# Reordering the two-score-set attentions of a four-layer transformer kernel

## The diff under test

The attention stages lose their `lag` of 2. In the mLSTM, TensorE turns unit i-1 in step i and multiplies the values of unit i-2. VectorE makes the probabilities of unit i in step i, behind that step's fill. ScalarE takes the exponentials ahead of the rounding of the step's chunks. GpSimd's lower parts (`on_pool`) begin one stage later, so that VectorE makes those of the four K chunks emitted in the mLSTM's slots. The difference attention has an order written out by hand.

```diff
--- before.py
+++ after.py
@@ -458,7 +458,7 @@
 
             dual = kind in ("mlstm", "difference")
             alone = all(len(un["heads"]) == 1 for un in units) if not dual else False
-            stage("attention", att=kind, units=units, alone=alone, u0=number("att", len(units)), bufs=2, lag=2,
+            stage("attention", att=kind, units=units, alone=alone, u0=number("att", len(units)), bufs=2,
                   sc=[banks[i] for i in (0, 1, 6, 7)] if dual else bank_pairs[0], pt=[banks[2]] if dual else bank_pairs[1],
                   ob=[banks[3]] if dual else banks[6:8], **more)
 
@@ -519,11 +519,11 @@
             H = enroll(residual_part(wo, o, 0, 0))
             K = memory_units(0, b, M[7])
             H += enroll(residual_part(wo, o, 0, 1))
-            on_pool[0] = True
             attention("mlstm", [head(ft[:, 6 + h, :], ft[:, 10 + h, :], 0, P, vt[:, :, 512 + h * P:512 + (h + 1) * P],
                                      ft[:, 18 + h, :], h=h) for h in range(4)],
                       fill={"pre": (M[7] + 1, M[7] + 1, 2), 0: (H[1] + 1, M[7] + 1, 2), 1: (K[1], K[0]), 2: (K[2], K[1]), 3: (K[3], K[2]), 4: (K[3] + 1, K[3])},
-                      tanh={6: M[7] + 1})
+                      tanh={5: M[7] + 1})
+            on_pool[0] = True
             heads_norm([(18 + h, 1, prow["ev_mlstm_gain"] + h) for h in range(4)] + memory_keys(0), P, "rows_cell",
                        fill={"pre": (H[3], H[2]), 0: (H[3] + 1, H[3] + 1)})
             parts = make_parts(ft[:, 18:22, :], 4, o, 4, ("qk_normed", n_of["norm_group"] - 6), by=ft[:, 14:18, :], scale=0.5)
@@ -1225,7 +1225,7 @@
                         turn(i - 1)
 
             def dual(st):
-                units, kind, bufs, lag = st["units"], st["att"], st["bufs"], st["lag"]
+                units, kind, bufs = st["units"], st["att"], st["bufs"]
                 sc, pt, ob = st["sc"], st["pt"], st["ob"]
 
                 def score(bank, q, k):
@@ -1266,14 +1266,28 @@
                         m = eng.matmul(ob[0][:, 0:SEQ], un["v"][:, k, :], probsT_flat[i % 2][:, k * SEQ:(k + 1) * SEQ], start=k == 0, stop=k == QT - 1)
                     m.then_inc(S["att_o"], 1)
 
-                for i in range(len(units) + lag + 1):
-                    if i < len(units):
-                        scores(i)
-                    fill(st, i)
-                    if 0 <= i - lag < len(units):
-                        turn(i - lag)
-                    if i - lag >= 1:
-                        values(i - lag - 1)
+                if kind == "mlstm":
+                    for i in range(len(units) + 2):
+                        if i < len(units):
+                            scores(i)
+                        fill(st, i)
+                        if 0 <= i - 1 < len(units):
+                            turn(i - 1)
+                        if i >= 2:
+                            values(i - 2)
+                else:
+                    scores(0)
+                    fill(st, 0)
+                    scores(1)
+                    fill(st, 1)
+                    turn(0)
+                    scores(2)
+                    values(0)
+                    scores(3)
+                    fill(st, 2)
+                    for i in range(1, 4):
+                        turn(i)
+                        values(i)
 
             def index(st):
                 for h in range(8):
@@ -1418,10 +1432,14 @@
                     split_upto(reach(st, slot))
                     evac_upto(st["fill"][slot][1])
 
-            def empty_and_fill(st, slot):
+            def empty(st, slot):
 
                 if slot in st["fill"]:
                     evac_upto(st["fill"][slot][1])
+
+            def round_ahead(st, slot):
+
+                if slot in st["fill"]:
                     split_upto(reach(st, slot))
 
             gated = [0]
@@ -1692,7 +1710,7 @@
                         flush(st["tanh"][i])
 
             def dual(st):
-                units, kind, bufs, lag, pt = st["units"], st["att"], st["bufs"], st["lag"], st["pt"]
+                units, kind, bufs, pt = st["units"], st["att"], st["bufs"], st["pt"]
 
                 def front(i):
                     u, b = st["u0"] + i, i % bufs
@@ -1713,15 +1731,28 @@
                         eng.wait_ge(S["att_o"], u - 1)
                     eng.activation(probsT_flat[b], pt[0], ACT.Copy).then_inc(S["att_pts"], 1)
 
-                for i in range(len(units) + lag + 1):
-                    if i < len(units) + lag:
-                        empty_and_fill(st, i)
-                    if i < len(units):
-                        front(i)
-                    if lag <= i < len(units) + lag:
-                        back(i - lag)
-                    if i in st.get("tanh", {}):
-                        flush(st["tanh"][i])
+                if kind == "mlstm":
+                    for i in range(len(units) + 2):
+                        empty(st, i)
+                        if i < len(units):
+                            front(i)
+                        round_ahead(st, i)
+                        if 0 <= i - 1 < len(units):
+                            back(i - 1)
+                        if i in st.get("tanh", {}):
+                            flush(st["tanh"][i])
+                else:
+                    front(0)
+                    round_ahead(st, 0)
+                    empty(st, 1)
+                    front(1)
+                    round_ahead(st, 1)
+                    back(0)
+                    front(2)
+                    front(3)
+                    round_ahead(st, 2)
+                    for i in range(1, 4):
+                        back(i)
 
             def index(st):
                 for h in range(8):
@@ -2321,15 +2352,34 @@
                     eng.wait_ge(S["att_o"], st["u0"] + i + 1)
                     eng.tensor_copy(units[i]["dst"], ob[0][:, 0:SEQ]).then_inc(S["att_done"], 1)
 
-                for i in range(len(units) + lag + 1):
-                    empty(st, i)
-                    if i < len(units):
-                        front(i)
-                    fill(st, i)
-                    if 1 <= i <= len(units):
-                        prob(i - 1)
-                    if i - lag >= 1:
-                        output(i - lag - 1)
+                if kind == "mlstm":
+                    for i in range(len(units) + 2):
+                        empty(st, i)
+                        if i < len(units):
+                            front(i)
+                        fill(st, i)
+                        if i < len(units):
+                            prob(i)
+                        if i >= 2:
+                            output(i - 2)
+                else:
+                    empty(st, 0)
+                    front(0)
+                    fill(st, 0)
+                    prob(0)
+                    empty(st, 1)
+                    front(1)
+                    fill(st, 1)
+                    prob(1)
+                    front(2)
+                    empty(st, 2)
+                    front(3)
+                    fill(st, 2)
+                    prob(2)
+                    output(0)
+                    prob(3)
+                    for i in range(1, 4):
+                        output(i)
 
             def index(st):
                 acc = other[0][0]
```

## The program it belongs to

```python
def mlstm_chunkwise(q, k, v, ig, lf):          # 4 heads of 128, run forward and on the flipped sequence
    def step(carry, inp):
        ...
        log_d = jnp.where(tril, bcum[..., :, None] - bcum[..., None, :] + ic[..., None, :], -jnp.inf)
        m_t = jnp.maximum(jnp.max(log_d, axis=-1), m_inter)
        dmat = jnp.exp(log_d - m_t[..., None])
        sc = jnp.einsum('bhtd,bhsd->bhts', qc, kc) * dmat
        num = jnp.einsum('bhts,bhsv->bhtv', sc, vc) + ...
        den = jnp.sum(sc, axis=-1) + ...
        h_out = num / jnp.maximum(jnp.abs(den), jnp.exp(-m_t))[..., None]

def differential_attention(q1, q2, k1, k2, v, lam, t5_table):   # 4 heads
        s1 = jnp.einsum('bhqd,bhkd->bhqk', a1, k1) + bias
        s2 = jnp.einsum('bhqd,bhkd->bhqk', a2, k2) + bias
        p = jax.nn.softmax(s1, axis=-1) - lam * jax.nn.softmax(s2, axis=-1)
        return jnp.einsum('bhqk,bhkd->bhqd', p.astype(v.dtype), v)
```

## Where the time went without the edit

| what | us |
|---|---|
| median of 3 runs (lowest to highest) | 2330.45 (2325.27 to 2331.26) |
| the profiled execution's own time / its span | 2323.17 / 2321.4 |
| TensorE busy / VectorE / ScalarE / GpSimd | 2224.4 (96%) / 1502.7 (65%) / 1107.6 (48%) / 354.8 (15%) |
| one 128x2048 lower part on VectorE (line 1834), one of 128x512 on GpSimd (line 846), mean | 2.26, 1.35 |
| four exponentials of one mLSTM unit on ScalarE (line 1703) | 1.71 |
| one evacuated residual unit on VectorE (line 1865) | 0.69 |
| mLSTM stage: unit 1's scores begin, last values begin | 143.29, 184.72 |
| difference stage: first scores begin, last values begin | 590.00, 622.73 |

### Profiler output for the unedited kernel

One profiled execution on the slowest core, in us unless ns is written; L12 is line 12 of the kernel. 1 busy time (PEld: TensorE's weight loads), 2 busy tenths in 40 slices (PEclk: granted clock), 3 DMA queues, 4 the chain that ended last, 5 costly groups with the idle time before them and its releaser, 6 DMA issues.

```text
span 2321.4 us, 40494 instructions
## 1 busy us (share of the span) xinstructions
PE 2224.4 (96%) x17496; PEld 2127.4 (92%) x17496; DVE 1502.7 (65%) x2198; ACT 1107.6 (48%) x1335; POOL 354.8 (15%) x300
## 2 busy tenths in 40 slices
PE   8988999998899999999999999999999999999998
PEld 7878899997689999999998799999999998899998
DVE  5656787843468788566766657666666566657655
ACT  5445554535455445334546455335334455545333
POOL 2760000054100000000445220000000015320000
PEclk9989999998999999999999999999999999999999
DMA  8643355543225555555653354454555553345552
GB/s 269 189 152 109 114 178 195 170 148 106 91 91 167 199 181 182 182 171 177 177 177 112 125 191 154 164 200 164 182 195 187 163 157 119 118 164 171 181 184 91
DMA packets 316740, 374.21 MB, mean 161 GB/s; under 512 B 27255, under 2 KB 283011, under 8 KB 315411
## 3 DMA queue, kind: packets, MB, share of 16 engines
q1 hardware_dynamic: 311635, 354.88, 47.0%
q0 software_dynamic: 3424, 11.50, 1.8%
q10 hardware_dynamic: 1504, 5.26, 0.6%
HBM read 362.43 MB, written 9.18 MB: 160 GB/s over the span
## 4 chain that ended last, share of the span: by engine, by line
PE 84%; DVE 8%; ACT 4%; issue 2%; DMA 0%; ACTq 0%; DVEq 0%
PE banks L878 23%; PE banks L881 22%; PE banks L879 22%; PE banks L919 3%; PE banks L920 3%; PE banks L923 3%; DVE wlo L1834 2%; PE banks L1144 1%; ACT whi L1395 1%; PE banks L1182 1%; PE banks L1054 1%; PE banks L1168 1%; DVE wk L2404 1%; PE banks L1041 1%; DVE x_lo L1894 1%
## 5 line engine op out<-in xcount | busy, mean ns | idle before, releaser
L878 PE MATMUL banks<-x_hi,wlo 128*128 128x256 f32 (+1 forms) x4344 | 1104.1, 287 | 21.2 <-DVE wlo L1834 6.9
L879 PE MATMUL banks<-x_lo,whi 128*128 128x256 f32 (+1 forms) x4344 | 1094.3, 285 | 0.0
L1395 ACT ACTIVATE whi<-raw 128x2048 fp32r<-128x2048 f32 (+3 forms) x340 | 637.8, 1878 | 601.5 <-PE banks L881 557.8
L878 PEld LDWEIGHTS banks<-x_hi,wlo 128*128 128x128 f32 (+1 forms) x4344 | 840.2, 193 | 41.4 <-issue 17.6
L879 PEld LDWEIGHTS banks<-x_lo,whi 128*128 128x128 f32 (+1 forms) x4344 | 840.8, 194 | 0.0
L1834 DVE TENSOR_TENSOR wlo<-raw,whi 128x2048 fp32r<-128x2048 f32 (+4 forms) x290 | 652.6, 2261 | 141.8 <-ACT whi L1395 141.2
L881 PE MATMUL banks<-x_hi,whi 128*128 128x256 f32 x4344 | 689.8, 285 | 0.0
L881 PEld LDWEIGHTS banks<-x_hi,whi 128*128 128x128 f32 x4344 | 597.6, 193 | 3.2
L846 POOL TENSOR_TENSOR wlo<-raw,whi 128x512 fp32r<-128x512 f32 x192 | 251.5, 1349 | 1138.0 <-ACT whi L1395 1138.0
L919 PE MATMUL banks<-x_hi,wlo 128*128 128x256 f32 (+1 forms) x624 | 168.5, 303 | 22.2 <-DVE xT L1865 5.8
L920 PE MATMUL banks<-x_lo,whi 128*128 128x256 f32 (+1 forms) x624 | 161.7, 292 | 0.0
(11 more groups left out here) (261 smaller groups left out, 1964.7 us busy)
## 6 DMA issues: line engine op xcount, KB each, us to landing
raw<-in_ffn_w_gu SPq DMA_DIRECT2D x88, 1024.0 KB, 5.2
raw<-in_ffn_w_down SPq DMA_DIRECT2D x66, 1024.0 KB, 5.3
raw<-in_ffn_w_up SPq DMA_DIRECT2D x44, 1024.0 KB, 5.1
raw<-in_w_in SPq DMA_DIRECT2D x38, 1024.0 KB, 5.3
raw<-in_ca_w_kv SPq DMA_DIRECT2D x16, 1024.0 KB, 5.2
raw<-in_od_w_in SPq DMA_DIRECT2D x12, 1024.0 KB, 5.2
raw<-in_ev_w_in SPq DMA_DIRECT2D x10, 1024.0 KB, 7.1
raw<-in_ca_w_q SPq DMA_DIRECT2D x8, 1024.0 KB, 5.2
```

The costliest lines, as they stand in the source:

```text
L878: eng.matmul(out, a[1], b[0], start=first and i == 0, stop=False, skip_group_check=True)
L879: eng.matmul(out, a[0], b[1], start=False, stop=False, skip_group_check=True)
L1395: eng.activation(whi[s % SETS][:, 0:ch["n"]], raw[i % SLOTS][:, 0:ch["n"]], ACT.Copy).then_inc(S["weights_hi"], 1)
```

## Forecast, written ahead of the run

The prediction took the kernel to be bound by TensorE, 96% busy. From 2330.5 us it added 2 for the mLSTM and 4.5 for the difference stage, giving 2337 us, range 2327 to 2344.

## Timing with the edit

Slower: a run takes 0.72% more time than it did.

The changed kernel took 2342.28 us, median of six runs (2337.61 to 2348.26), against 2324.14 us (2322.24 to 2331.26) for the kernel before in six runs. The ratio is 1.0072, with a 95% interval from 1.0059 to 1.0085: slower by 0.72%, about 17 us (the two medians are 18.1 us apart).

The account below looks back on a forecast made before the run.

Parts of the forecast that it names:

- the 5.76 us that TensorE waited for the scores of the mLSTM's unit 2: mLSTM: this wait would go, but TensorE would wait about 5 us for a bank after unit 1's scores instead.
- units 1 and 2 would cost 15 and 11.5 us in series: mLSTM: VectorE and ScalarE would need about 15 and 11.5 us in series for these units, against 9 of TensorE's work.
- the mLSTM would end 2 us later: End of the mLSTM: its last values would end near 188.2 us instead of 185.8, counted as 2 us more.
- the term for GpSimd: mLSTM: taking four chunks from GpSimd would remove the slow operations beside it; no loss was counted for GpSimd.
- unit 0's probabilities in the difference attention would come 2 us earlier: Start of the difference stage: the probabilities of its first unit would come 2 us earlier than before the change.
- the split ahead of output 0 would hold up the difference attention: Difference stage: slot 2's split delays output 0, which gates values 1; TensorE idles some 8 us; 4 to 5 us more.
- the clock is the term: Difference stage: TensorE's clock may fall after idling some 8 us; included in the 4 to 5 us more.
- The sum, 6.5 us: Whole kernel: 2 us more in the mLSTM plus 4.5 us more in the difference stage.
- The strongest way to the other side: Unit 0's bank stall does not form, the 5.76 us wait goes, difference stage breaks even: about 2324 us; chance of faster 0.18.

## Review

### Why the prediction was right in its direction and short in its size

The main cause of the measured outcome: in both attentions the change put the preparation of the next weight chunk (1.9 us of rounding on ScalarE, then 2.3 us of splitting on VectorE) ahead of a unit's probabilities, in the chain that TensorE ends up waiting for. With one chunk of the difference attention rounded and split behind the probabilities instead, that stage went from 42.6 to 33.6 us (33.9 before the change) and the kernel from a ratio of 1.0072 to 1.0004. With the mLSTM's splits put behind its probabilities, that stage went from 58.3 to 51.5 us (52.9 before). In the mLSTM the long chain met a second thing at its end, GpSimd's last chunk, which made unit 3's probabilities 3.7 us slower; with the splits behind the probabilities the same slow operations cost nothing, and the long chain without them was not run. The two parts of the change are independent: with the difference part alone the kernel took 2336.53 us, with the mLSTM part alone 2329.77, against 2324.68 for the kernel before.

That the forecast time of 2337 us came within 5 us of the measured 2342.3 is in part luck. It was counted from 2330.5 us, the median of the first three runs of the kernel before; in six runs it was 2324.1. The change itself was forecast at 6.5 us and measured at about 17, and the upper end of the range, 2344, allowed 13.5 us over the 2330.5, less than the measured change.

- **That the 5.76 us that TensorE waited for the scores of the mLSTM's unit 2 would move rather than go: right.** TensorE waits 6.42 us ahead of the first K unit instead. I had said about 5. The count ahead of it held too: unit 0's probabilities end at 149.0 us on the time of the kernel before (the stage begins at 137.02 instead of 133.01), and I had said 149.2.
- **That units 1 and 2 would cost 15 and 11.5 us in series against TensorE's 9: the series right, the wait not there.** From the first of unit 1's minima to the last of its probabilities VectorE and ScalarE take 154.09 to 167.46, 13.4 us (14.6 with the two banks emptied ahead); unit 2 takes 167.38 to 178.55, 11.2 us. But TensorE was busy for 13.4 and 10.4 us of these, as it worked off the projection units that the bank had held up. What the series cost came out only at unit 3's turn.
- **That the mLSTM would end 2 us later: the direction right, the term too small; it measured 5.4 us.** The missing part is at its end. I took GpSimd out of the sum, counting four chunks taken from it; five were, but it still makes one chunk of the stage, and the new order puts that chunk beside unit 3's probabilities: two pairs of operations took 2.48 and 2.76 us where the same work takes 0.62 and 0.88 undisturbed, 3.7 us more. TensorE then waited 3.89 us, its granted clock was 0.50 between 189 and 197 us, and two of the last value products took 1.91 and 2.04 us (four multiplications each, 1.03 at full clock). By an estimate from these rows the stage without that chunk beside unit 3 would have lasted 53.1 us, 0.3 more than before; so the 2 us that I gave to the chain alone were rather too much, and the term for GpSimd, which I put at nothing, was about 5. No run shows this split; with the probabilities ahead of the splits the same chunk cost unit 3 as much and the stage still lasted only 51.5 us.
- **That unit 0's probabilities in the difference attention would come 2 us earlier: wrong.** They end 15.2 us into the stage, 15.3 before. The split ahead of them waits for a second rounding on ScalarE (608.61 to 610.52 us), and beside GpSimd's pieces two operations behind it take 1.04 and 1.58 us instead of 0.23 and 0.62. It did not matter for the end of the stage.
- **That the split ahead of output 0 would hold up the difference attention: right, and the size was off; predicted 4 to 5 us, measured 8.7.** I counted output 0 at 621.9 us; aligned by the stage's first scores (590.00 before, 601.43 after) it came at 622.7. What I counted too short was the chain behind it, from output 0 to the last output copy: I put it at 6.1 us, and it took 9.9. With the last chunk split late it took 6.8. So the clock is the term that was mis-sized: I wrote that it "may fall", and it fell and stayed at half for all of this chain, which is worth 3 us besides the 6.0 of the wait. With a wait of 1.31 us instead of 7.28 it did not fall at all.
- **The sum, 6.5 us: it measured 14.2 in the two stages and about 17 by the ratio (18.1 between the medians).** The two terms were mis-sized by 3.4 and 4.2 us. The 2 to 4 us that remain lie inside the scatter of the runs (the changed kernel's six span 10.7 us), and no run here places them. Stages and ratio do not always agree to that size: with the difference attention's last split late the stages are together 5.1 us longer than before in the profiled execution, while the ratio of 1.0004 allows at most 3.5 us (its upper bound, 1.0015). What makes up for the rest is open; the profiled execution was the slowest of that kernel's ten (2333.71 us; their median is 2325.77).
- **The strongest way to the other side, that the bank stall does not form: it did form.** Whether it costs by itself is open; in the mLSTM it shrank to 3.22 us together with the rest when the splits moved. In the difference attention I found a second bank wait afterwards, 2.64 us, which I had not foreseen, and took it for half of the loss. Emptying that bank first brought unit 1's scores 4.4 us earlier and left the stage at 42.9 us: it was off the path.

It was not the added work on VectorE: the kernel before with only the five lower parts moved to it took 2322.4 us, a ratio of 0.999 (0.9981 to 1.0).

### What to carry to other kernels

When work that prepares the next tile (rounding, splitting, emptying) shares an in-order engine with a dependent chain, put it in the time in which that engine waits for another, not between two links of the chain: the same five splits cost nothing in one order and, together with one chunk on GpSimd at a bad moment, 5.4 us in another. Write the order of each engine out as one list and follow one unit through all of them. Price a wait of TensorE with the slow-clock work behind it: here 7.3 us of waiting brought another 3 us.

### What the runs showed of the hardware that I had not expected

- **A clock that falls behind a long wait can stay down through a thin tail.** Behind the 7.28 us wait all work of the difference attention's tail, which is itself broken by waits of 0.69 us and copies, stayed at the lower of the two levels (1.2 instead of 2.4 GHz; the granted clock was 0.50 over 634.7 to 645 us). With the wait at 1.31 us the same tail, with as many small gaps, ran at 1.00 over 624 to 632 us. It need not last: before the change the clock also fell behind the 2.81 us wait (617.62 us) and was back by the product at 621.02 us, with 0.57 over 617 to 621 us and 1.00 over 621 to 624 us:

```profile
618.49 1.91 PE L1266 MATMUL banks<-wk,vt 128*128 128x256 f32 x4
...
621.02 1.10 PE L1266 MATMUL banks<-wk,vt 128*128 128x256 f32 x4
```

Nor does the length of the wait decide alone: behind the same bank wait of 2.64 us the granted clock was 0.61 over 611 to 615 us in the changed kernel, and 1.00 over 607 to 611.5 us in the one with the late split.
- **GpSimd beside VectorE is a matter of which operation meets it.** Before the change, under 15.33 us of GpSimd's subtractions, VectorE's custom operations that read PSUM kept their 0.42 us and a reciprocal its 0.18, while an operation on 128x4 elements took 1.10 and another 1.20 us where they take 0.16 alone, and the two pairs on 128x256 in SBUF took 2.38 and 2.77 instead of 0.62 and 0.88. It goes both ways: beside a 128x2048 split of VectorE (2.38 us for 2.29) GpSimd's four pieces took 7.01 us instead of 5.04. The Trainium skill, page "SBUF — State Buffer", section "SBUF: two separate sides", says that GpSimd and those VectorE operations that run in a two-port mode or read two inputs from SBUF share one pair of ports under an exclusive lock, which the one that starts first holds for its whole instruction. The rows here agree with it as far as they go: the operations with an input in PSUM kept their time, and each slowed operation named here lost 0.88 to 1.04 us whatever its size, less than one GpSimd piece (1.27 us). In which mode the slowed ones ran, no row shows.
